# One layer step: the samples' heads, the gated heads and the key sums moved in order, and one end tile's second choice added by VectorE

## The chip, the core and the metric

The kernel runs on one core of one Trainium2 chip. The metric is device time in microseconds (us), measured from outside the program; a profiled execution also has a span, from its first to its last instruction. TensorE's instructions are PE in the profile, VectorE is DVE, ScalarE is ACT, GpSimd is POOL, and SyncE, which issues most of the DMAs, is SP (its queue: SPq).

## What is computed

One step of a decoder layer, for 512 prompt positions and 8 samples of one position each, all of width 1024. Cut to what matters here:

```python
h = rmsnorm(x, ln1_g)
u, va, q, k, v = split(h @ w_in)                    # 512 columns each; q and k are rotated
a_out = u * (causal(w_s) @ rmsnorm(va) + b_s)       # gated heads, chunks of 128 positions
b_out = merged dilated attention of q, k, v         # 8 heads; samples use cached keys and values
x = x + concat(a_out, b_out) @ w_out
h = rmsnorm(x, ln2_g)
gates = top group of 4, top 2 of its 8 experts
x = x + sum over the two choices: gate * down(silu(h @ w_gate) * (h @ w_up))
y = rmsnorm(x, lnf_g)
```

## The kernel before

The rows lie in five tiles: four of the prompt (tiles 0 to 3, 128 positions each) and tile 4, the 8 samples. Every engine has a program of its own, written out by hand in the order in which it executes it; engines meet at semaphores alone. The order of the code is therefore the order of the work, and an instruction that waits holds up everything behind it on its engine.

**The projections.** The five column groups of `w_in` come in the order q, k, va, v, u, then the two halves of `w_out` (groups 5 and 6). Each group of weights arrives as four pieces of fp32. ScalarE makes the high fp16 part of a piece (`split_high(group, piece)`, line 798), VectorE the low part (`split_low`, L1134, which counts `w_split`), and TensorE multiplies in three passes (L1700). A projection of one tile is 24 matmuls into a PSUM bank `acc[n % 2]`, where n is the unit's number in `UNITS`; `free_wait` lets a unit begin only when the unit two before it has been taken out of its bank.

**The key sums.** GpSimd multiplies each sample's cached keys by its query (L693, counted by `prods`) into one buffer, and VectorE sums the products by head (`sum_prod(b)`, L1181, counted by `sums`). The product of sample b waits for the sum of sample b - 1. VectorE's program for the k group takes, tile by tile, the rotation of the keys (`rope`, L1167 to L1175), `split_low(2, t)` for the weights of the next group (va), and a key sum.

**The gated heads.** After the attention's tasks have spread their filling work, `uu[:, t]` holds the gated heads of tile t. `turn_head("sgu", t)` transposes them on TensorE (L1664), ScalarE copies the high part out (L788), VectorE the low part (`low_head`, L1121). All four prompt tiles use the same PSUM bank, so that a turn waits until VectorE has taken out the one before. `TURN_AFTER` says after which of the 32 tasks this happens: 28, 29, 30 and 31 for tiles 0 to 3.

**The samples' heads.** VectorE masks what the samples' attention gave (`heads_masked`, L1380), TensorE folds it into `fin` (L1967) and turns the samples' gated heads. ScalarE then takes, in this order: the last prompt tile's attention (`high_att`, L910), `fin` (L950), the samples' gated heads, and `split_high(6, 3)`, the last piece of all the weights. VectorE follows with the low parts, `split_low(6, 3)`, and only then `add_out(0, 0)` (L1394), which adds the first unit of the output projection to x and frees its bank.

**The output projection.** `project_out(t, half)` is a unit of 24 matmuls: 12 on the gated heads, 12 on the attention. Before, TensorE's order is: tile 0's first half, the samples' heads, tile 1's first half, tile 2's first half, and so on.

**The experts.** SyncE begins to load expert weights (`whole(0)`, L467) once `w_split` stands at 28, that is behind `split_low(6, 3)`. Sixteen pairs of experts go through seven slots of memory; results are scattered to `expert_rows` in DRAM.

**The end.** The two expert rows of every position are read back, added with their gates, squared, and normed. Tiles 4, 0 and 2 (`BY_VECTOR`) are added by VectorE. Tiles 1 and 3 (`BY_PE`) are added by TensorE in PSUM banks: x times the identity first, then each choice's rows times a diagonal of gates (L2135), two choices of two halves for each tile. ScalarE takes the squares from the banks (`square3_banks`, L1089 to L1095), VectorE norms them (`final_norm_banks`, L1636).

## Time and profile before

| | |
|---|---|
| Device time, median of 3 runs | 408.63 us (408.22 to 409.97) |
| Device time of the profiled execution | 408.46 us |
| Its span | 406.4 us |
| Mean granted TensorE clock | 0.989 |
| PE busy | 381.4 us (94%) |
| DVE, ACT, POOL busy | 216.6, 152.7, 73.5 us |

The numbers are read as follows. The span is 2.1 us shorter than the device time of the same execution, which has the start and the end of the program in it too. An engine's busy time says little by itself: what a moved instruction is worth is read from the place where an engine waits, from the row's idle time in square brackets and the releaser behind the arrow. TensorE's granted clock is a share of full speed.

### The profile page before, as it was taken

How to read it: one execution, taken by the hardware profiler on the slowest of the kernel's cores; microseconds unless marked ns; L12 is line 12 of the kernel's file. 1: busy time of each engine (PE TensorE's matmuls, PEld its weight loads, DVE VectorE, ACT ScalarE, POOL GpSimd, SP SyncE). 2: the span in 40 equal slices, each digit the busy share in tenths (PEclk: the TensorE clock that was granted, in tenths of full speed). 3: DMA queues.
4: the chain of work that ended last, by engine and by line, in shares of the span. 5: the costliest groups of instructions: out<-in, count | busy, mean ns of one | idle time of the engine just before them, and what ended most of it. 6: DMA issues, size and time to landing. Idle time of an engine off the chain costs nothing. (4 is left out here: it accounts for less than half of the span.)

```text
span 406.4 us, 6562 instructions
## 1 busy us (share of the span) xinstructions
PE 381.4 (94%) x2530; PEld 207.1 (51%) x2530; DVE 216.6 (53%) x437; ACT 152.7 (38%) x334; POOL 73.5 (18%) x60
## 2 busy tenths in 40 slices
PE   6999998999999999998899999879999999999784
PEld 5445543444444344464444567655655556564461
DVE  2988899966965574485521535832222313221194
ACT  4744311335454473447321555212231212222053
POOL 0004646400600000000000000350313233211100
PEclk9899999999999999999999999989999999999998
DMA  8994978764132257710199996999999999995395
GB/s 280 377 299 139 328 215 254 262 208 146 65 123 86 105 156 202 246 71 2 38 355 410 409 417 211 390 371 388 407 409 409 412 409 408 400 402 234 128 367 209
DMA packets 42467, 109.18 MB, mean 269 GB/s; under 512 B 7880, under 2 KB 8648, under 8 KB 42432
## 3 DMA queue, kind: packets, MB, share of 16 engines
q1 hardware_dynamic: 36288, 95.31, 64.1%
q0 software_dynamic: 5856, 12.81, 8.3%
q10 hardware_dynamic: 288, 0.59, 0.5%
q8 instruction: 22, 0.36, 0.4%
q14 instruction: 13, 0.11, 0.1%
HBM read 100.00 MB, written 16.94 MB: 288 GB/s over the span
## 5 line engine op out<-in xcount | busy, mean ns | idle before, releaser
L1700 PE MATMUL bank<-weights_split,tokens_split 128*128 128x512 f16 x576 | 132.6, 381 | 3.0 <-DVE tokens_split L1121 1.6
L1700 PEld LDWEIGHTS bank<-weights_split,tokens_split 128*128 128x128 f16 x576 | 54.8, 98 | 72.6 <-issue 9.4
L693 POOL TENSOR_TENSOR big<-big,middle 128x1536 f32<-128x1536 f32 x8 | 28.4, 3547 | 72.7 <-DMA middle<-sample_q 37.0
L2072 PE MATMUL bank<-big,tokens_split 128*64 128x256 f32 x320 | 38.4, 395 | 0.4 <-ACT tokens_split L1035 0.3
L1577 DVE TENSOR_TENSOR middle<-bank,middle 128x128 f32<-128x128 f32 x16 | 4.7, 292 | 54.3 <-ACT middle L1040 54.3
L743 POOL DMA_INDIRECT expert_rows<-weights_split,middle x16 | 16.0, 1002 | 76.3 <-PE bank L2058 50.4
L2072 PEld LDWEIGHTS bank<-big,tokens_split 128*64 128x64 f32 x320 | 22.8, 141 | 13.2 <-issue 2.7
L1134 DVE SCALAR_TENSOR_TENSOR weights_split<-middle,weights_split 128x1024 f16<-128x1024 f32 x16 | 25.6, 1624 | 1.4 <-ACT weights_split L798 1.2
L905 ACT ACTIVATE middle<-bank 128x128 f32<-128x128 f32 (+3 forms) x32 | 13.9, 434 | 32.3 <-PE bank L1794 32.2
L1040 ACT ACTIVATE middle<-bank 128x128 f32<-128x128 f32 x16 | 4.4, 278 | 55.7 <-PE bank L2072 55.7
L709 POOL DMA_DIRECT2D h_rows<-middle x5 | 2.7, 542 | 119.2 <-ACT middle L995 119.2
L1700 PE MATMUL bank<-weights_split,big 128*128 128x512 f16 x96 | 22.0, 379 | 0.0
L1584 DVE COPY weights_split<-bank 128x512 f32<-128x512 f32 x16 | 11.1, 692 | 19.2 <-PE bank L2091 16.8
L1394 DVE SCALAR_TENSOR_TENSOR x<-bank,x 128x512 f32<-128x512 f32 (+1 forms) x10 | 6.9, 689 | 27.0 <-PE bank L1700 25.1
L1227 DVE CUSTOM_DVE_ANT_0 middle<-bank,big 128x128 f32<-128x128 f32 (+3 forms) x32 | 15.4, 485 | 9.3 <-PE bank L1786 9.1
L2009 PE MATMUL bank<-half_consts 128*128 128x256 f16 x176 | 19.9, 273 | 0.0
L2091 PE MATMUL bank<-big,middle 128*64 128x512 f32 x80 | 19.0, 595 | 0.6 <-ACT middle L1045 0.6
L1052 ACT ACTIVATE weights_split<-bank 128x512 f32<-128x512 f32 x16 | 9.6, 598 | 24.2 <-PE bank L2091 21.9
L2009 PEld LDWEIGHTS bank<-half_consts 128*128 128x128 f16 x176 | 17.1, 98 | 2.5 <-issue 0.6
L897 ACT ACTIVATE middle<-middle,negm 128x128 f32<-128x128 f32 (+3 forms) x32 | 17.8, 555 | 0.0
L798 ACT ACTIVATE weights_split<-middle 128x1024 f16<-128x1024 f32 x16 | 16.3, 1049 | 2.1 <-DMA middle<-in_w_in 2.1
L1134 DVE SCALAR_TENSOR_TENSOR weights_split<-big,weights_split 128x1024 f16<-128x1024 f32 x12 | 14.7, 1223 | 4.2 <-ACT weights_split L798 4.2
(218 smaller groups left out, 575.7 us busy)
## 6 DMA issues: line engine op xcount, KB each, us to landing
big<-in_w_gate SPq DMA_DIRECT2D x10, 1024.0 KB, 11.8
big<-in_w_up SPq DMA_DIRECT2D x10, 1024.0 KB, 15.9
big<-in_w_down SPq DMA_DIRECT2D x10, 1024.0 KB, 17.8
middle<-in_w_in SPq DMA_DIRECT2D x16, 512.0 KB, 6.7
big<-in_cache_win_k SPq DMA_DIRECT2D x24, 256.0 KB, 4.4
middle<-in_cache_win_v SPq DMA_DIRECT2D x24, 256.0 KB, 4.4
big<-in_w_out SPq DMA_DIRECT2D x8, 512.0 KB, 7.3
big<-expert_rows SPq DMA_DIRECT2D x8, 512.0 KB, 8.2
```

The source lines that it names most:

```text
L693: nc.gpsimd.tensor_tensor(prod[:, :, :], kring[:, b % 2], qb[:, b % 2, :].unsqueeze(1).to_broadcast([P, NPAT, W]), ALU.mult).then_inc(prod ...
L743: nc.gpsimd.indirect_dma_start(out=y2_dram, out_offset=bass.IndirectOffsetOnAxis(ap=index, axis=0), in_=yrow[:, b, :], in_offset=None, bou ...
L798: nc.scalar.activation(wg[:, n % 2, 0, 2 * i:2 * i + 2, :], pieces(n)[i], ACT.Copy, scale=W_UP).then_inc(w_high, 1)
L897: nc.scalar.activation(rows, rows, ACT.Exp, scale=-1.0, bias=negm[:, n:n + 1], accum_out=den[:, n:n + 1]).then_inc(exp_done, 1)
L905: nc.scalar.activation(pt_sb[:, n % 2, 0:width], ptb[:, 0:width], ACT.Copy).then_inc(pt_copied, 1)
L1134: V.scalar_tensor_tensor(out=wg[:, n % 2, 1, 2 * i:2 * i + 2, :], in0=pieces(n)[i], scalar=W_UP, in1=wg[:, n % 2, 0, 2 * i:2 * i + 2, :], ...
L1227: V.tensor_tensor_reduce(out=sp_sb[:, n % 4, 0:width], in0=sbk[n % 2][:, 0:width], in1=mask[:, (3 - i) * P:4 * P], scale=-SCALE, scalar=3. ...
L1584: V.tensor_copy(yrow[:, b, 512:1024], (acc, tp)[b][1][:, :]).then_inc(y_d, 1)
L1700: ins = T.matmul(out, (hT if rows is None else rows)[:, high_low, k if rows is None else k - 4, tokens], wg[:, place, part, k, columns], s ...
L2009: T.matmul(sbk[1][:, 0:2 * P], before_h, half_consts[:, :, :], start=True, stop=True)
L2072: ins = T.matmul((ptb, ovb)[b][e * CAP:(e + 1) * CAP, 0:2 * FE], xT[:, b, k, e * CAP:(e + 1) * CAP], places[slot][:, 0:2, e, k * FE:(k + 1 ...
L2091: ins = T.matmul((acc, tp)[b][half][e * CAP:(e + 1) * CAP, :], hidT[:, b, e * CAP:(e + 1) * CAP], places[slot][:, 2, e, half * 512:(half + ...
```

## The change

There are four edits. Nothing is added to the arithmetic or removed from it, but for the second choice of tile 3, which another engine adds.

1. **Key sums.** The sums of samples 4 and 5 leave the key tiles' loop: sample 4's now stands behind the samples' own key rotation, sample 5's in the next loop, behind `split_low(3, 1)`.
2. **Gated heads.** The turns of tiles 0, 1, 2 move from the tasks 28, 29, 30 to 29, 30, 31; tile 3's follows after the last task, on TensorE, ScalarE and VectorE.
3. **Samples' heads.** TensorE now does the first half of the output projection of tile 1 (`project_out(1, 0)`) before the samples' heads, and not after them.
4. **The end.** SyncE reads the rows of tile 1 (first and second choice) before those of tile 3. TensorE adds both choices of tile 1, then the first choice of tile 3. The second choice of tile 3 is added by VectorE (`add_second`): two instructions that read the bank and the rows and write `x_end`; the squares and the last norm of tile 3 then read `x_end`.

```diff
-TURN_AFTER = {28: ("sgu", 0), 29: ("sgu", 1), 30: ("sgu", 2), 31: ("sgu", 3)}
+TURN_AFTER = {29: ("sgu", 0), 30: ("sgu", 1), 31: ("sgu", 2)}
...
-            for k in range(2):
-                for t in BY_PE:
+            for t in BY_PE:
+                for k in range(2):
                     read_rows(sp, t, k)
...
+            turn_head("sgu", NT - 2)
             high_att(NT - 2)
             act.wait_ge(fin_ready, 1)
...
-                    act.wait_ge(rows_gated, 2 * i + half + 1)
-                    nc.scalar.activation(hflat[:, half * 512:(half + 1) * 512], (acc, tp)[i][half][:, :], ACT.Square,
+                    if i == 0:
+                        act.wait_ge(rows_gated, half + 1)
+                    else:
+                        act.wait_ge(mixed, NT - len(BY_PE) + half + 1)
+                    summed = acc[half][:, :] if i == 0 else x_end[:, t, half * 512:(half + 1) * 512]
+                    nc.scalar.activation(hflat[:, half * 512:(half + 1) * 512], summed, ACT.Square,
...
-                if t < 3:
+                if t < 2:
                     sum_prod(2 + t)
-            sum_prod(5)
+            sum_prod(4)
...
                     split_low(3, t)
+                if t == 1:
+                    sum_prod(5)
...
+            low_head("sgu", NT - 2)
             left(dve, ("u", NT - 1))
             V.tensor_tensor(us, us, tmp8, ALU.mult).then_inc(sgu_s_ready, 1)
...
+            def add_second(t):
+                i = BY_PE.index(t)
+                dve.wait_ge(second_in[i], 16)
+                for half in range(2):
+                    at = slice(half * 512, (half + 1) * 512)
+                    dve.wait_ge(rows_gated, 2 * i + half + 1)
+                    V.scalar_tensor_tensor(out=x_end[:, t, at], in0=rows[:, t, 1, at], scalar=gates[:, 1, t:t + 1],
+                                           in1=(acc, tp)[i][half][:, :], op0=ALU.mult, op1=ALU.add).then_inc(mixed, 1)
...
             final_norm(2)
+            add_second(3)
             final_norm_banks(1, 1)
             final_norm_banks(3, 2)
...
+            turn_head("sgu", NT - 2)
             project_out(0, 0, range(4, KD))
+            project_out(1, 0)
             pe.wait_ge(heads_masked, 1)
...
             turns(("sgu", NT - 1), quarter(uu[0:NS, 4]))
-            project_out(1, 0)
             project_out(2, 0)
...
-            for k in range(2):
-                for i, t in enumerate(BY_PE):
-                    pe.wait_ge(rows_in[t] if k == 0 else second_in[i], 16)
-                    for half in range(2):
...
+            for i, k in ((0, 0), (0, 1), (1, 0)):
+                t = BY_PE[i]
+                pe.wait_ge(rows_in[t] if k == 0 else second_in[i], 16)
+                for half in range(2):
```

Three places show how the rows stand. The line numbers of the kernel after are some 20 higher from the middle of the file on: its matmuls of the projections are L1720, its transposes L1684.

The first place is TensorE behind the attention's last task: `64x128` rows are the last heads' values, `128x128` from `big` the turn of a gated tile, `128x512` the output projection, `128x8` the samples' heads. Before, it has these rows:

```order
L1808 MATMUL bank<-middle,big 64x128 [waits pt_copied]
L1808 MATMUL bank<-middle,big 64x128 x7
L1664 MATMUL bank<-ident,big 128x128 [waits tp_free_vector,acc_free_vector]
L1664 MATMUL bank<-ident,big 128x128 x3
L1700 MATMUL bank<-weights_split,big 128x512 [waits att_low]
L1700 MATMUL bank<-weights_split,big 128x512 x11
L1967 MATMUL bank<-small,big 128x8 [waits heads_masked]
L1967 MATMUL bank<-small,big 128x8 x3
L1664 MATMUL bank<-ident,big 128x8 [waits tp_free_scalar,sgu_s_ready]
L1664 MATMUL bank<-ident,big 128x8 x3
L1700 MATMUL bank<-weights_split,tokens_split 128x512 [waits tp_free_vector,w_split,acc_free_scalar]
L1700 MATMUL bank<-weights_split,tokens_split 128x512 x11
```

In the kernel before, the samples' heads follow tile 0's unit, and tile 1's unit follows them. The changed kernel has, in the same place:

```order
L1684 MATMUL bank<-ident,big 128x128 [waits tp_free_vector,acc_free_vector]
L1684 MATMUL bank<-ident,big 128x128 x3
L1684 MATMUL bank<-ident,big 128x128 [waits tp_free_vector,acc_free_vector]
L1684 MATMUL bank<-ident,big 128x128 x3
L1720 MATMUL bank<-weights_split,big 128x512 [waits att_low]
L1720 MATMUL bank<-weights_split,big 128x512 x11
L1720 MATMUL bank<-weights_split,tokens_split 128x512 [waits tp_free_vector,w_split,acc_free_scalar]
L1720 MATMUL bank<-weights_split,tokens_split 128x512 x11
L1720 MATMUL bank<-weights_split,big 128x512 [waits att_low]
L1720 MATMUL bank<-weights_split,big 128x512 x11
L1989 MATMUL bank<-small,big 128x8 [waits heads_masked]
L1989 MATMUL bank<-small,big 128x8 x3
```

The turn of the last gated tile stands directly behind the one before it, and the 24 matmuls of tile 1's unit stand ahead of the samples' heads. Directly behind the samples' heads the changed kernel goes on with the samples' turn and tile 2's unit:

```order
L1684 MATMUL bank<-ident,big 128x8 [waits tp_free_scalar,sgu_s_ready]
L1684 MATMUL bank<-ident,big 128x8 x3
L1720 MATMUL bank<-weights_split,tokens_split 128x512 [waits tp_free_vector,w_split,acc_free_vector]
L1720 MATMUL bank<-weights_split,tokens_split 128x512 x11
L1720 MATMUL bank<-weights_split,big 128x512 [waits att_low]
```

Tile 2's unit, with its wait for `acc_free_vector`, has the same place as before, but it now follows the samples' turn and no longer a unit of 24 matmuls.

The second place is VectorE at the same time, in the changed kernel: the last attention tile's low part, the low parts of `fin` (`128x4x8`) and of the samples' gated heads, the last piece of weights, and the first addition of the output projection.

```order
L1247 SCALAR_TENSOR_TENSOR big<-bank,big 128x4x128 [waits att_high]
L1391 SCALAR_TENSOR_TENSOR tokens_split<-bank,tokens_split 128x4x8 [waits fin_high]
L1126 SCALAR_TENSOR_TENSOR tokens_split<-bank,tokens_split 128x4x8 [waits turn_high]
L1139 SCALAR_TENSOR_TENSOR weights_split<-big,weights_split 128x1024 [waits w_high]
L1438 MEMSET middle 128x36 [waits pv_done]
L1402 SCALAR_TENSOR_TENSOR x<-bank,x 128x512 [waits acc_ready,vector_step]
```

This row of six is as it was before; the first row that waits for `fin_high` now waits for a later place of TensorE's program.

The third place is VectorE in the key tiles' loop, where `sT<-big` is a key sum, `weights_split` a piece of weights, and `8x512` the samples' key rotation. Before, it has these rows:

```order
L1175 TENSOR_TENSOR big<-big,bank 128x512 [waits acc_free_vector]
L1134 SCALAR_TENSOR_TENSOR weights_split<-middle,weights_split 128x1024 [waits w_high,k_ready]
L1181 TENSOR_REDUCE sT<-big 128x3x8 [waits prods]
L1167 TENSOR_TENSOR big<-bank,big 128x512 [waits acc_ready]
L1168 TENSOR_TENSOR bank<-bank,big 128x8x32
L1169 TENSOR_TENSOR bank<-bank,big 128x8x32
L1175 TENSOR_TENSOR big<-big,bank 128x512 [waits acc_free_vector]
L1134 SCALAR_TENSOR_TENSOR weights_split<-middle,weights_split 128x1024 [waits w_high,k_ready]
L1167 TENSOR_TENSOR big<-bank,big 8x512 [waits sample_sum]
L1168 TENSOR_TENSOR bank<-bank,big 8x8x32
L1169 TENSOR_TENSOR bank<-bank,big 8x8x32
L1175 TENSOR_TENSOR big<-big,bank 8x512 [waits vector_step]
```

In the kernel before, a key sum stands between two tiles' work. The changed kernel has, from the same row on:

```order
L1180 TENSOR_TENSOR big<-big,bank 128x512 [waits acc_free_vector]
L1139 SCALAR_TENSOR_TENSOR weights_split<-middle,weights_split 128x1024 [waits w_high,k_ready]
L1172 TENSOR_TENSOR big<-bank,big 128x512 [waits acc_ready]
L1173 TENSOR_TENSOR bank<-bank,big 128x8x32
L1174 TENSOR_TENSOR bank<-bank,big 128x8x32
L1180 TENSOR_TENSOR big<-big,bank 128x512 [waits acc_free_vector]
L1139 SCALAR_TENSOR_TENSOR weights_split<-middle,weights_split 128x1024 [waits w_high,k_ready]
L1172 TENSOR_TENSOR big<-bank,big 8x512 [waits sample_sum]
L1173 TENSOR_TENSOR bank<-bank,big 8x8x32
L1174 TENSOR_TENSOR bank<-bank,big 8x8x32
L1180 TENSOR_TENSOR big<-big,bank 8x512 [waits vector_step]
L1186 TENSOR_REDUCE sT<-big 128x3x8 [waits prods,k_ready]
```

The sum of sample 4 has moved behind the samples' rotation; that of sample 5, which stood there, has moved thirteen rows further on.

## Rows read from the trace of the kernel before

**Rows 1.** The page, part 1: busy us, share of the span, instructions of each engine.
```profile
PE 381.4 (94%) x2530; PEld 207.1 (51%) x2530; DVE 216.6 (53%) x437; ACT 152.7 (38%) x334; POOL 73.5 (18%) x60
```

**Rows 2.** Timeline of VectorE, 64 to 72 us: start, us, engine, line, operation [idle before].
```profile
64.87 1.74 DVE L1181 TENSOR_REDUCE sT<-big 128x24 f32<-128x1536 f32 x1
66.53 0.68 DVE L1167 TENSOR_TENSOR big<-bank,big 128x512 f32<-128x512 f32 x1
...
68.63 2.64 DVE L1134 SCALAR_TENSOR_TENSOR weights_split<-middle,weights_split 128x1024 f16<-128x1024 f32 x1
```

**Rows 3.** Timeline of PE, 59 to 73 us: third and fourth key tile, first gated tile.
```profile
59.27 5.35 PE L1700 MATMUL bank<-weights_split,tokens_split 128*128 128x512 f16 x24
...
65.95 4.06 PE L1700 MATMUL bank<-weights_split,tokens_split 128*128 128x512 f16 x18
71.33 1.47 PE L1700 MATMUL bank<-weights_split,tokens_split 128*128 128x512 f16 x6 [1.33 <-DVE weights_split L1134]
```

**Rows 4.** Timeline of PE, 187 to 209 us: turns, output projection, samples' heads.
```profile
187.42 0.66 PE L1664 MATMUL bank<-ident,big 128*128 128x128 f32 x4
...
189.64 0.63 PE L1664 MATMUL bank<-ident,big 128*128 128x128 f32 x4 [1.13 <-DVE tokens_split L1121]
...
194.52 0.66 PE L1664 MATMUL bank<-ident,big 128*128 128x128 f32 x4
195.02 2.75 PE L1700 MATMUL bank<-weights_split,big 128*128 128x512 f16 x12
199.32 1.06 PE L1967 MATMUL bank<-small,big 128*128 128x8 f32 x8 [1.55 <-DVE big L1380]
...
200.65 2.76 PE L1700 MATMUL bank<-weights_split,tokens_split 128*128 128x512 f16 x12
...
205.84 2.75 PE L1700 MATMUL bank<-weights_split,tokens_split 128*128 128x512 f16 x12
```

**Rows 5.** Timeline of ScalarE and VectorE, 200 to 204 us: what follows the samples' heads.
```profile
200.42 0.20 ACT L950 ACTIVATE tokens_split<-bank 128x32 f16<-128x32 f32 x1 [3.11 <-PE bank L1967]
...
200.91 1.05 ACT L798 ACTIVATE weights_split<-big 128x1024 f16<-128x1024 f32 x1
...
201.99 1.22 DVE L1134 SCALAR_TENSOR_TENSOR weights_split<-big,weights_split 128x1024 f16<-128x1024 f32 x1 [0.75 <-ACT weights_split L798]
...
203.29 0.69 DVE L1394 SCALAR_TENSOR_TENSOR x<-bank,x 128x512 f32<-128x512 f32 x1
```

**Rows 6.** Timeline of SyncE, 203 us: the first of the experts' loads.
```profile
203.31 0.38 SPq L467 DMA_DIRECT2D big<-in_w_gate  x1
```

**Rows 7.** Timeline of PE, 269 to 289 us: the experts' first matmuls, and a later pair's.
```profile
269.41 1.09 PE L2058 MATMUL bank<-ident,tokens_split 128*128 128x128 f32 x8 [1.88 <-DMA tokens_split<-h_rows,middle]
270.75 5.36 PE L2072 MATMUL bank<-big,tokens_split 128*64 128x256 f32 x32 [0.25 <-ACT tokens_split L1035]
...
285.01 3.67 PE L2072 MATMUL bank<-big,tokens_split 128*64 128x256 f32 x32
```

**Rows 8.** Timeline of PE, 378 us: the end tiles' first matmuls.
```profile
378.64 3.67 PE L2127 MATMUL bank<-big,ident 128*128 128x512 f32 x8 [2.42 <-DMA big<-tokens_between]
```

**Rows 9.** Stretches: us, busy us of each engine, granted clock (PEclk), DMA share.
```profile
245.00:250.00 5.00, 5.00 (x35) 3.02 (x33) 2.62 (x6) 2.35 (x6) 0.52 (x1) 1.00 0.31 109
272.00:273.00 1.00, 1.00 (x8) 0.58 (x6) 0.00 (x0) 0.00 (x0) 0.26 (x1) 0.50 1.06 422
377.00:378.00 1.00, 0.00 (x0) 0.00 (x0) 0.28 (x1) 0.18 (x1) 0.00 (x0) 1.00 0.44 156
```

**Rows 10.** Timeline of the end, 393 to 404 us: gated sums, squares, last norms.
```profile
393.82 7.11 PE L2135 MATMUL bank<-big,middle 128*128 128x512 f32 x16 [1.68 <-DMA big<-expert_rows]
...
398.39 0.60 ACT L1089 ACTIVATE tokens_split<-bank 128x512 f32<-128x512 f32 x1 [1.77 <-PE bank L2135]
...
400.34 0.17 DVE L1623 RECIPROCAL stat<-stat 128x1 f32<-128x1 f32 x1 [2.20 <-ACT stat L1095]
...
402.34 1.41 DVE L1636 SCALAR_TENSOR_TENSOR big<-bank,stat,big 128x512 f32<-128x512 f32 x2
```

More of the change, by code:

```diff
@@ L1635, in final_norm_banks @@
                     at = slice(half * 512, (half + 1) * 512)
-                    ins = V.scalar_tensor_tensor(out=x_end[:, t, at], in0=(acc, tp)[BY_PE.index(t)][half][:, :],
+                    summed = acc[half][:, :] if t == BY_PE[0] else x_end[:, t, at]
+                    ins = V.scalar_tensor_tensor(out=x_end[:, t, at], in0=summed,
                                                  scalar=v, in1=gain_end[:, at], op0=ALU.mult, op1=ALU.mult)
@@ L2130, in _ @@
             pe.wait_ge(diags_set, 2 * len(BY_PE))
-            for k in range(2):
-                for i, t in enumerate(BY_PE):
-                    pe.wait_ge(rows_in[t] if k == 0 else second_in[i], 16)
-                    for half in range(2):
-                        ins = T.matmul((acc, tp)[i][half][:, :], gate_diag[:, i, k], rows[:, t, k, half * 512:(half + 1) * 512],
-                                       start=False, stop=k == 1)
-                        if k == 1:
-                            ins.then_inc(rows_gated, 1)
+            for i, k in ((0, 0), (0, 1), (1, 0)):
+                t = BY_PE[i]
+                pe.wait_ge(rows_in[t] if k == 0 else second_in[i], 16)
+                for half in range(2):
+                    ins = T.matmul((acc, tp)[i][half][:, :], gate_diag[:, i, k], rows[:, t, k, half * 512:(half + 1) * 512],
+                                   start=False, stop=k + i == 1)
+                    if k + i == 1:
+                        ins.then_inc(rows_gated, 1)
 def scattered(n, b):
```

## Prediction

> **What bounds the kernel now.** I read the page's busy times first: TensorE is busy for 381.4 us, 94% of the span [rows 1]. So almost everything that moves the end moves it by adding a wait to TensorE's program or by taking one out, and the places to read are the few in which a PE row has idle time in brackets. A change on another engine counts only through such a place, or behind TensorE's last matmul. The change touches three of them. At 71 us the first gated tile stops for 1.33 us until VectorE has split a piece of weights [rows 3]. Around 188 to 200 us a turn waits 1.13 us for its bank, and the samples' heads wait 1.55 us for VectorE's masked heads [rows 4]. At the end TensorE's gated sums release a chain on ScalarE and VectorE, which finishes the span [rows 10]. From 205.84 us on TensorE goes through the output projection, so a delay there reaches the routing and the experts whole.
>
> **Key sums: 1.3 us less.** The piece that TensorE lacks at 71 us is split at 68.63 us, behind the third key tile's sum (64.87 us, 1.74 us) and the fourth tile's rotation (66.53 us) [rows 2]. Without the sum the rotation can begin at 64.87, since the fourth tile's matmuls begin at 59.27 and take 5.35 us [rows 3]. All that follows is 66.53 - 64.87 = 1.66 us earlier, and the split, which now ends at 68.63 + 2.64 = 71.27, ends at 69.6. TensorE finishes its first 18 matmuls at 65.95 + 4.06 = 70.0 [rows 3], so the whole 1.33 us goes. The sum isn't free, only moved: 1.74 us of VectorE stand behind the samples' rotation, and GpSimd's next product, and through it the next cached keys and the last piece of the v weights in SyncE's queue, come some microseconds later. I cost that at nothing: the same total of VectorE's work lies ahead of the first gated tile's squares, and the pieces of v are first needed behind four gated tiles of 5.35 us each. If that cover were gone, the price would be at most the gain. The term's bounds are 0 and -1.33 us; I take -1.33, because its row names the instruction that moves.
>
> **Gated heads: nothing.** I write times as in the trace of before, and take the 1.33 us off at the end. Taking a turn out of the stream moves what follows up by 195.02 - 194.52 = 0.50 us [rows 4]. The last turn inside the loop then begins at 194.02 and ends 0.66 us later, at 194.68. Tile 3's turn follows with nothing between, and needs the same bank: ScalarE's and VectorE's copies must be done first. The rows show what such a pair costs: from the end of one turn, 187.42 + 0.66 = 188.08, to the start of the next, 189.64, 1.56 us [rows 4]. So tile 3's turn begins at 196.24 and tile 0's second dozen of matmuls at 196.74. A unit of 24 takes 205.84 - 200.65 = 5.19 us, a dozen 2.60 [rows 4]. Tile 1's unit begins at 199.34 and ends at 204.53. The wait of 1.55 us at the samples' heads is gone, since tile 1's unit gives VectorE 5.19 us for the masking; a new one of 1.56 us has come. The two cancel.
>
> **Samples' heads: 3.4 us more.** This is the term that decides. Before, the samples' heads begin at 199.32, and tile 1's unit behind them, 5.19 us long, covers a chain on two other engines: ScalarE copies `fin` (200.42) and splits the last piece of weights (200.91, 1.05 us), VectorE takes the low part (201.99, 1.22 us) and only then adds the first projection unit (203.29, 0.69 us), which frees its bank [rows 5]. That ends at 203.98, 4.66 us behind the start of the samples' heads. Tile 2's unit, which wants that bank, begins at 205.84 without a wait [rows 4]. In the changed kernel the cover stands ahead of the samples' heads. They begin at 204.53, and with the samples' turn take 200.65 - 199.32 = 1.33 us, to 205.86. The chain behind them is the same and in the same order, so that the bank is free at 204.53 + 4.66 = 209.2. TensorE has nothing else to do and stands for 3.3 us; tile 2's unit begins 209.2 - 205.84 = 3.4 us late. The addition has had its matmuls since 199.3: it waits only because it stands behind the split in VectorE's queue.
>
> The same split releases the experts' first load, at 203.31 [rows 6], which comes 204.53 - 199.32 = 5.2 us later. I cost that at nothing: in the stretch 245 to 250 us the DMA share is 0.31 [rows 9], so that 0.69 x 5 = 3.5 us of it are idle ahead of the next loads, and these wait for TensorE, which is 3.4 us later itself. Together that covers 5.2.
>
> **The clock: 1.3 us more.** A wait of TensorE can cost more than its length. Behind the wait of 1.88 us ahead of the experts, and another of 0.25, the granted clock is 0.50 at 272 us, that is 1.2 GHz [rows 7, 9], and 32 matmuls take 5.36 us where a later pair's take 3.67: 1.69 us [rows 7]. Behind the wait of 2.42 us at 378 us it stays at 1.00, 2.4 GHz, even while TensorE stands [rows 8, 9]. The new wait, 3.3 us, is longer than both and begins behind rows of 8 columns, so I take it for nearer to the first. [...] I take 1.3, between 0.85 and 1.69. The Trainium skill ("TensorE: Matmul & The Clock Gate", the part on what is actually happening) says that the throttled state is the default and that activity releases it; by that the fall is to be expected here and the sum is with this term, while by the row at 378 us it is without. The trace agrees at 272 us and not at 378 us.
>
> **The end: 0.6 us less.** The 16 gated matmuls begin at 393.82 and take 7.11 us, 0.44 each [rows 10]. ScalarE's first square begins at 398.39, when tile 1's first half has had its second choice, behind ten of them. With tile 1 first, six do: its squares begin four matmuls, 1.7 us, sooner, at 396.7, and its root is ready before 398.7. Tile 3's first choice is complete in its first half behind ten matmuls, at 398.4, and VectorE, idle for 2.20 us ahead of 400.34, adds the second choice there. The price of such an addition is not in the trace at this place; the nearest rows are an addition from a bank at 0.69 [rows 5] and a norm at 1.41 / 2 = 0.7 [rows 10]. The second half ends near 400.0, its square and root on ScalarE near 401.0. VectorE then has tile 1's norm, to 401.6, and tile 3's, 0.2 + 1.41 us, to 403.15. Before, it ends at 402.34 + 1.41 = 403.75. VectorE is now the bound, and 0.6 us is what is left. Bounds: 0 (the halves are added late) to -0.9.
>
> **The sum.** -1.33 + 3.35 - 0.6 + 1.3 = 2.7 us on the profiled execution's own 408.46 us (span 406.4 and 2.1 around it): 411.2 us. The median of the runs shown is 408.63, 0.2 above that execution, which the range takes in.
>
> **The rivals.**
> *The clock stays up.* For it: the row at 378 us. Against it: the length of the wait. Time: 408.46 + 1.4 = 409.9 us.
> *A fall elsewhere goes away.* What follows the wait meets the experts' start at another moment, and the fall at 272 us may not come, 1.69 us less: 411.2 - 1.7 = 409.5 us.
> *The stall doesn't form*, so that the change is faster. It would need the bank to be free by 205.9, that is, the chain of rows 5 to be hidden as before. For it speaks only that VectorE and ScalarE are otherwise idle there; against it that neither may pass its wait for the samples' heads. The point from which it decides is a chain under 1.3 us instead of 4.66. Time: 408.46 - 1.33 - 0.6 = 406.5 us.
> *The experts' loads come too late.* If the idle DMA time at 245 us isn't to be had, since stores or other loads fill it, the 5.2 us exceed TensorE's delay by 1.8: 413.0 us.
>
> **How the numbers follow.** About 0.5%, 2 us, is what a measurement of this kernel can tell from no change; faster is below 406.6, slower above 410.7. The forecast, with a fall of 0.85 to 1.69 us at the new wait, gives 410.7 to 411.6: 0.50. The clock stays up: 0.25. The fall at 272 us goes: 0.12. No stall: 0.06. Loads too late: 0.07. Slower is then 0.48 of the forecast and 0.07, 0.55; same 0.25 + 0.12 + 0.02 = 0.39; faster 0.06. The range leaves out the stall that doesn't form and most of the late loads, and takes in the bounds of the key sums and the end: 409.0 to 412.2 us.
>
> **What would show it.** The PE row of the first gated tile at 70 us has no idle time ahead of its last six matmuls. Ahead of tile 3's turn stands a wait of 1.5 us on VectorE's low part. The samples' heads begin without a wait. Tile 2's first unit carries the largest new wait, 3.3 us, released by VectorE's addition, and the clock is 0.50 in one of the stretches behind it. The experts' first load is issued near 203.3 + 5.2 - 1.3 = 207.2 us. At the end VectorE has no gap ahead of tile 1's norm. I am wrong if tile 2's unit has no wait, if the wait at 70 us is still there or has only moved to the v tiles, or if PE rows of the experts begin to wait for weights.

## The result, and the profile after

The changed kernel takes 410.56 us (median; 409.66 to 411.93), the kernel before beside it 408.37 (407.02 to 411.13): a ratio of 1.0045, 95% interval 1.0028 to 1.0062, so some 1.8 us (1.1 to 2.5) more. On another occasion the ratio was 1.0049 (1.0029 to 1.0070). It is slower, within the forecast's range, 0.6 us below the forecast. The executions of one kernel spread over 2 us and more, and a profile is one of them: this one is of an execution of 411.87 us (span 409.8), 1.3 above the median, and a second one below is of 410.16.

The first line of the page after, to be held against [rows 1], gives engine, busy time, share of the span and number of instructions:

```profile
PE 381.8 (93%) x2526; PEld 207.2 (51%) x2526; DVE 216.8 (53%) x439; ACT 153.1 (37%) x334; POOL 73.2 (18%) x60
```

TensorE is 0.4 us busier, while the span is 3.4 us longer: what came, on balance, is waiting. The balance hides that some rows grew and others shrank, as the rows below show. TensorE's rows after at the first two of the prediction's three places follow (start, length, line, tiles, shape, count, idle time before and its releaser):

```profile
65.98 5.35 PE L1720 MATMUL bank<-weights_split,tokens_split 128*128 128x512 f16 x24
71.17 1.04 PE L1684 MATMUL bank<-ident,big 128*128 128x128 f32 x8
...
194.84 0.63 PE L1684 MATMUL bank<-ident,big 128*128 128x128 f32 x4 [1.56 <-DVE tokens_split L1126]
195.30 2.75 PE L1720 MATMUL bank<-weights_split,big 128*128 128x512 f16 x12
197.89 2.75 PE L1720 MATMUL bank<-weights_split,tokens_split 128*128 128x512 f16 x12
...
203.07 0.95 PE L1989 MATMUL bank<-small,big 128*128 128x8 f32 x8
203.96 0.41 PE L1684 MATMUL bank<-ident,big 8*128 8x8 f32 x4
207.69 5.18 PE L1720 MATMUL bank<-weights_split,tokens_split 128*128 128x512 f16 x12 [3.32 <-DVE x L1402]
212.70 2.75 PE L1720 MATMUL bank<-weights_split,big 128*128 128x512 f16 x12
```

Against [rows 3], the 24 matmuls run through without the wait of 1.33 us, and the next turns begin at 71.17 instead of 72.64, for which the kernel before has this row:

```profile
72.64 1.04 PE L1664 MATMUL bank<-ident,big 128*128 128x128 f32 x8
```

Against [rows 4], the wait of 1.55 us ahead of the samples' heads is gone and one of 1.56 stands ahead of tile 3's turn. Tile 2's first unit has the new wait, 3.32 us. It begins 207.69 - 205.84 = 1.85 us later than before, which is 3.32 - 1.47, and its second dozen 212.70 - 208.43 = 4.27 later: the first dozen has lost another 2.4 us. The other engines at that place, after, against [rows 5] and [rows 6]:

```profile
204.06 0.20 ACT L951 ACTIVATE tokens_split<-bank 128x32 f16<-128x32 f32 x1 [7.42 <-PE bank L1989]
204.56 1.05 ACT L798 ACTIVATE weights_split<-big 128x1024 f16<-128x1024 f32 x1
205.64 1.23 DVE L1139 SCALAR_TENSOR_TENSOR weights_split<-big,weights_split 128x1024 f16<-128x1024 f32 x1 [0.75 <-ACT weights_split L798]
206.94 1.29 DVE L1402 SCALAR_TENSOR_TENSOR x<-bank,x 128x512 f32<-128x512 f32 x2
206.95 0.38 SPq L467 DMA_DIRECT2D big<-in_w_gate  x1
```

It is the same chain, copy, high part, low part, and last the addition that frees the bank. The addition's matmuls had been done since 197.9. The dozen's 2.4 us are in the windows of single us (busy time of PE, PEld, DVE, ACT, POOL, then the granted clock, the DMA share, GB/s), which answer to [rows 9]:

```profile
205.00:206.00 1.00, 0.00 (x0) 0.00 (x0) 0.36 (x1) 0.60 (x1) 0.00 (x0) 0.89 0.48 61
206.00:207.00 1.00, 0.00 (x0) 0.00 (x0) 0.96 (x3) 0.00 (x0) 0.00 (x0) 0.50 0.96 352
212.00:213.00 1.00, 1.00 (x5) 0.41 (x4) 0.00 (x0) 0.00 (x0) 0.00 (x0) 0.69 1.06 438
276.00:277.00 1.00, 1.00 (x12) 0.69 (x10) 0.00 (x0) 0.00 (x0) 0.13 (x1) 1.00 1.02 406
```

The clock falls to 0.50, 1.2 GHz, while TensorE still stands, and comes back during the 213th us. In the experts' first 32 matmuls, where it was 0.50 before (at 272 us), it is 1.00 (at 276 us). TensorE in the experts' stretch and behind it, after, against [rows 7] and [rows 8]:

```profile
274.62 3.67 PE L2093 MATMUL bank<-big,tokens_split 128*64 128x256 f32 x32 [0.25 <-ACT tokens_split L1036]
...
371.85 3.67 PE L2093 MATMUL bank<-big,tokens_split 128*64 128x256 f32 x32 [1.24 <-DMA big<-in_w_up]
...
382.63 5.37 PE L2148 MATMUL bank<-big,ident 128*128 128x512 f32 x8 [2.60 <-DMA big<-tokens_between]
```

The first 32 matmuls take 3.67 us where they took 5.36. But the last pair now waits 1.24 us for weights, and x times the identity, 3.67 us before, takes 5.37. That fall costs at most 0.3 us at the end: the gated sums begin at 397.70, 11.48 us behind SyncE's first read of the rows (386.22), and where TensorE waits for the rows they begin 11.2 to 11.5 behind it. The end, after, against [rows 10]:

```profile
402.33 1.53 DVE L1635 SCALAR_TENSOR_TENSOR big<-big,middle,bank 128x512 f32<-128x512 f32 x2 [0.41 <-PE bank L2156]
403.98 1.41 DVE L1655 SCALAR_TENSOR_TENSOR big<-bank,stat,big 128x512 f32<-128x512 f32 x2
405.49 1.42 DVE L1655 SCALAR_TENSOR_TENSOR big<-big,stat 128x512 f32<-128x512 f32 x2
```

VectorE has no gap ahead of tile 1's norm any more, and it ends at 405.49 + 1.42 = 406.91, against 403.75 before.

Three times sum this up. S is SyncE's issue of the first expert load that stands behind the stores of x in its queue, and so behind TensorE's output projection (before, the stores are issued from 224.94 to 249.42). R is its first read of the expert rows. E is the end of VectorE's last norm. For the kernel before, then after:

```profile
249.46 0.43 SPq L470 DMA_DIRECT2D big<-in_w_down  x1
382.66 5.03 SPq L475 DMA_DIRECT2D big<-expert_rows  x10
```

```profile
253.73 0.43 SPq L470 DMA_DIRECT2D big<-in_w_down  x1
386.22 4.89 SPq L475 DMA_DIRECT2D big<-expert_rows  x10
```

S is 4.27 us later, R - S is 0.71 shorter (132.49 for 133.20), E - R 0.40 shorter (20.69 for 21.09): 3.16 us in this profile.

### The profile page after: what moved, and what is told of

It is laid out like the page before. It is cut to its first block, busy times and chain, and to the rows that moved or that the text cites. A ratio compares the mean times of both kernels' runs of the same rounds, so it can differ in the third digit from the quotient of the medians.

```text
span 409.8 us, 6557 instructions
## 1 busy us (share of the span) xinstructions
PE 381.8 (93%) x2526; PEld 207.2 (51%) x2526; DVE 216.8 (53%) x439; ACT 153.1 (37%) x334; POOL 73.2 (18%) x60
## 4 chain that ended last, share of the span: by engine, by line
PE 83%; DMA 8%; DVE 3%; issue 2%; SPq 2%; ACT 1%; DVEq 0%; POOL 0%; ACTq 0%; POOLq 0%
PE bank L1720 36%; PE bank L2093 11%; PE bank L2112 5%; DMA big<-tokens_between 4%; PE bank L1684 4%; PE bank L2030 3%; PE bank L1806 3%; PE bank L1814 3%; PE bank L2079 3%; PE bank L1828 3%; PE bank L1743 2%; PE bank L1973 2%; DMA tokens_split<-h_rows,middle 2%; PE bank L1861 2%; DMA middle<-in_w_in 2%
## 5 line engine op out<-in xcount | busy, mean ns | idle before, releaser
L1720 PE MATMUL bank<-weights_split,tokens_split 128*128 128x512 f16 x576 | 135.1, 387 | 5.0 <-DVE x L1402 3.3
L1720 PEld LDWEIGHTS bank<-weights_split,tokens_split 128*128 128x128 f16 x576 | 55.4, 99 | 76.2 <-issue 12.4
L2093 PE MATMUL bank<-big,tokens_split 128*64 128x256 f32 x320 | 36.7, 382 | 1.6 <-DMA big<-in_w_up 1.2
L1139 DVE SCALAR_TENSOR_TENSOR weights_split<-middle,weights_split 128x1024 f16<-128x1024 f32 x16 | 24.5, 1560 | 1.4 <-ACT weights_split L798 1.2
L1720 PE MATMUL bank<-weights_split,big 128*128 128x512 f16 x96 | 22.0, 379 | 0.0
L1684 PE MATMUL bank<-ident,big 128*128 128x128 f32 (+1 forms) x92 | 12.9, 275 | 4.9 <-DVE tokens_split L1126 2.7
```

The source lines that it names most:

```text
L1139: V.scalar_tensor_tensor(out=wg[:, n % 2, 1, 2 * i:2 * i + 2, :], in0=pieces(n)[i], scalar=W_UP, in1=wg[:, n % 2, 0, 2 * i:2 * i + 2, :], ...
L1684: ins = T.transpose(tp[bank][:, c * m:(c + 1) * m], src, ident[0:m, 0:m])
L1720: ins = T.matmul(out, (hT if rows is None else rows)[:, high_low, k if rows is None else k - 4, tokens], wg[:, place, part, k, columns], s ...
L2093: ins = T.matmul((ptb, ovb)[b][e * CAP:(e + 1) * CAP, 0:2 * FE], xT[:, b, k, e * CAP:(e + 1) * CAP], places[slot][:, 0:2, e, k * FE:(k + 1 ...
```

## The experiments

The first theory was that the order of VectorE's program makes the whole loss: the addition that frees the bank stands behind work that waits for the samples' heads. The rivals were the late expert loads, and the clock alone. The table has every kernel's S, R - S and E - R from its profile, and its ratio to the kernel before, measured beside it.

| kernel | S | R - S | E - R | E | ratio (95%) |
|---|---|---|---|---|---|
| before | 249.46 | 133.20 | 21.09 | 403.75 | 1 |
| after | 253.73 | 132.49 | 20.69 | 406.91 | 1.0045 (1.0028 to 1.0062) |
| after, again | 252.18 | 132.50 | 20.51 | 405.19 | 1.0049 (1.0029 to 1.0070) |
| after, heads undone | 247.88 | 132.40 | 20.69 | 400.97 | 0.9940 (0.9915 to 0.9964) |
| before + heads | 253.32 | 132.61 | 21.58 | 407.51 | 1.0076 (1.0044 to 1.0108) |
| after, addition first | 247.14 | 133.07 | 20.61 | 400.82 | 0.9932 (0.9907 to 0.9956) |
| after, wait filled | 251.00 | 132.39 | 22.08 | 405.47 | 1.0035 (1.0013 to 1.0058) |
| before + key sums | 250.55 | 132.30 | 23.04 | 405.89 | 0.9988 (0.9958 to 1.0018) |
| before + turns | 249.94 | 132.23 | 21.13 | 403.30 | 0.9978 (0.9961 to 0.9995) |
| before + end | 248.75 | 132.24 | 20.53 | 401.52 | 0.9989 (0.9963 to 1.0016) |
| after, addition and split first | 247.09 | 132.93 | 20.50 | 400.52 | 0.9915 (0.9897 to 0.9934) |
| addition first, end filled | 247.52 | 132.42 | 22.46 | 402.40 | 0.9972 (0.9949 to 0.9994) |
| the same, gather filled too | 247.59 | 132.26 | 22.55 | 402.40 | 0.9970 (0.9951 to 0.9989) |
| wait and end filled | 252.55 | 132.79 | 23.55 | 408.89 | 1.0063 (1.0036 to 1.0090) |

One profile is one execution, and S has in it what that execution lost before the change acts at all. TensorE's first gated tile begins at 65.95 before [rows 3] and at 65.98 after, but elsewhere at 65.15 to 67.20, for instance with the wait filled and with the addition first:

```profile
65.67 5.35 PE L1720 MATMUL bank<-weights_split,tokens_split 128*128 128x512 f16 x24
65.18 5.35 PE L1722 MATMUL bank<-weights_split,tokens_split 128*128 128x512 f16 x24
```

Counted from that row, S is 183.51 before, 187.75 after, 187.03 in the second profile after (from 65.15), 185.33 with the wait filled and 181.96 with the addition first. So the fall of the clock is worth 187.75 - 185.33 = 2.42 us and in the second profile 1.70, and the wait 185.33 - 181.96 = 3.37, which is what their rows say; without either, the change gains 1.55 us up to S.

### The samples' heads undone

```diff
             project_out(0, 0, range(4, KD))
-            project_out(1, 0)
             pe.wait_ge(heads_masked, 1)
...
             turns(("sgu", NT - 1), quarter(uu[0:NS, 4]))
+            project_out(1, 0)
             project_out(2, 0)
```

> The changed kernel with the samples' heads put back ahead of tile 1's unit; key sums, turns and end as changed. Theory (the cost is the wait of 3.3 us at tile 2's unit and the clock that falls behind it): both go, the clock is 1.00 at 205 to 213 us, no PE row there waits over 0.5 us, and what is left is -1.3 from the key sums and -0.5 from the end: 406.5 us beside a before of 408.4. Rival (the turns' new wait of 1.56 us or the moved key sums carry the cost): the time stays at 409.5 or more.

405.89 us, for 408.64 of the kernel before. TensorE's row at tile 2's first unit has no idle time:

```profile
204.26 2.75 PE L1720 MATMUL bank<-weights_split,tokens_split 128*128 128x512 f16 x12
```

Without this one edit the other three gain 0.6%. So this edit is what makes the kernel slower.

### The samples' heads alone

The same edit the other way round, in the kernel before.

> The kernel before with nothing but the samples' heads moved behind tile 1's unit. Theory: the wait of 1.55 us ahead of the samples' heads goes, a wait of 3.3 us on VectorE's first addition comes, so tile 2's unit begins 1.8 us late, and the clock falls behind it for 0.85 to 2.4 us more: 410.2 us without a fall, 411 to 412.6 with one, beside 408.4. Rival (the cost needs the later turns): same as before within 0.5 us.

412.04 us, 0.76% more. The wait is there, to the hundredth as in the changed kernel, and behind it a fall that is a little longer (5.30 us for 5.18):

```profile
207.11 5.30 PE L1700 MATMUL bank<-weights_split,tokens_split 128*128 128x512 f16 x12 [3.32 <-DVE x L1394]
```

### VectorE's addition ahead of its wait

In the changed kernel; TensorE's order stays, VectorE's program is written otherwise:

```diff
+            dve.wait_ge(pv_done, len(TWOS))
+            step(V.memset(L[:, NT - 1, :], 0.0))
+            add_out(0, 0)
             dve.wait_ge(fin_high, 1)
...
             split_low(6, 3)
```

The three lines leave their old place behind `split_low(6, 3)`.

> The changed kernel with one thing moved: VectorE does the first addition of the output projection ahead of the low part of the samples' heads and not behind the last piece of weights. Theory: the bank is free before TensorE asks for it, the wait at tile 2's unit is under 0.2 us, the clock stays 1.00, and the time is 406.5 us if the experts' loads, which still begin some 5 us later than before, are covered by idle DMA time. Rival (the loads are not covered): the same rows at the projection, but PE waits for experts' weights at the last pairs, 1 to 2 us, and the time is 407.5 to 408.3 us.

405.92 us, the same as with the edit undone. The unit follows the samples' turn without a wait:

```profile
203.16 0.41 PE L1686 MATMUL bank<-ident,big 8*128 8x8 f32 x4
203.51 2.76 PE L1722 MATMUL bank<-weights_split,tokens_split 128*128 128x512 f16 x12
```

That settles the cause. The samples' heads may stand where the change puts them; what costs is the order of VectorE's program, in which the addition stands too late. The experts' first load is still late here, at 206.16, and E is within 0.3 us of the next run's, in which that load is early; that speaks against the rival.

### The addition and the last split ahead of the wait

As before, and also `split_high(6, 3)` on ScalarE and `split_low(6, 3)` on VectorE ahead of their waits for the samples' heads, so that the loads are free to start.

```diff
             turn_head("sgu", NT - 2)
             high_att(NT - 2)
+            split_high(6, 3)
             act.wait_ge(fin_ready, 1)
...
             turn_head("sgu", NT - 1)
-            split_high(6, 3)
...
+            add_out(0, 0)
+            split_low(6, 3)
             dve.wait_ge(fin_high, 1)
```

> The changed kernel with VectorE's addition and both halves of the last weight split moved ahead of the wait for the samples' heads, so that the experts' first load is issued near 200 us instead of 206.2. My theory: no gain over the addition moved alone (405.9): the slots are full before the stores of x are done, the stream then stands idle until S, and R - S is 132.2 to 133.2 as in every kernel so far; 405.6 to 406.2. Rival: the earlier loads shorten the experts' stretch, R - S is under 131.5, and the time is 0.7 us or more below 405.9.

405.61 us, ratio 0.9915, where the addition alone gave 0.9932; the intervals overlap. The first load is issued 6.3 us earlier than with the addition alone, at 199.83, and S and E are 0.05 and 0.30 us earlier. SyncE's first load, and the DMA share (next to last) of the stretch in which S lies:

```profile
199.83 0.38 SPq L467 DMA_DIRECT2D big<-in_w_gate  x1
...
245.00:250.00 5.00, 5.00 (x54) 4.09 (x52) 2.93 (x5) 2.32 (x8) 0.52 (x1) 1.00 0.54 164
```

and the same stretch with the addition alone moved:

```profile
245.00:250.00 5.00, 5.00 (x54) 4.09 (x52) 2.92 (x5) 2.28 (x7) 0.52 (x1) 1.00 1.03 417
```

Loads that start earlier end in idle DMA time around S; loads that start later use that time up. Of all the kernels that ran, the best are this one, the addition alone and the heads undone, within each other's intervals.

### The wait filled with idle matmuls

TensorE gets 28 matmuls that nobody reads at the place where it waits in the changed kernel.

```diff
             turns(("sgu", NT - 1), quarter(uu[0:NS, 4]))
+            keep_on(28)
             project_out(2, 0)
```

> The changed kernel with 28 matmuls of 256 columns, whose result nobody reads, put where TensorE waits for the bank (28 x 0.11 = 3.1 us). It measures the clock apart from the wait: the wait's length stays, TensorE doesn't stand. Theory (part of the cost is the clock): the granted clock stays 1.00, tile 2's first dozen takes 2.75 us and not 5.18, and the median falls by 0.8 to 2.4 us below the changed kernel's 410.6, to 408.2 to 409.8. Rival (the wait alone costs): 410.6, unchanged.

410.35 us: mostly a miss, 0.4 to 0.6 us better than the changed kernel by the ratios, which is less than the intervals can tell, though the clock does stay up:

```profile
203.98 3.23 PE L1987 MATMUL bank<-half_consts 128*128 128x256 f16 x28
207.37 2.76 PE L1720 MATMUL bank<-weights_split,tokens_split 128*128 128x512 f16 x12 [0.16 <-DVE x L1402]
...
379.99 6.68 PE L2149 MATMUL bank<-big,ident 128*128 128x512 f32 x8 [3.12 <-DMA big<-tokens_between]
386.50 9.99 PE L1987 MATMUL bank<-half_consts 128*128 128x256 f16 x90
396.33 5.32 PE L2157 MATMUL bank<-big,middle 128*128 128x512 f32 x12
```

S is 2.73 us earlier than in the profile after and 1.18 earlier than in the second one, so the clock's share did arrive there (0.31 of the 2.73 was there at the first gated tile). In this profile it is spent at the end. Another fall makes the 8 matmuls of x times the identity take 6.68 us, the 90 idle ones behind them end at 396.3, 12.9 us behind R, and the gated sums start only then; where they wait for their rows they start 11.2 to 11.5 behind R. E - R is 22.08 for 20.5 to 20.7.

### The wait and the end filled

To take that fall away, 24 more idle matmuls ahead of x times the identity.

```diff
             work(0)
             more = pe.value_load(flag[0:1, 0:1], min_val=0, max_val=1)
...
+            keep_on(24)
             pe.wait_ge(y_a, PAIRS)
             pe.wait_ge(y_d, PAIRS)
```

> The changed kernel with the wait at tile 2's unit filled by 28 idle matmuls, as in the run before, and with 24 more, 2.6 us, where TensorE waits for the last scattered results ahead of x times the identity. Three times are read: S, when SyncE issues the first expert load behind the stores of x (251.0 in the run with one fill), R, when it issues the first read of the expert rows, and E, the end of VectorE's last norm. My theory: the one fill did keep the clock up and S came sooner, but a longer fall at x times the identity (8 matmuls in 6.68 us for 3.67) pushed the gated sums behind the rows' arrival, and E - R grew from 20.6 to 22.1. With this second fill the 8 matmuls take 3.67 us, E - R is back at 20.5 to 20.8, R - S stays at 132.2 to 132.6, and the median is 0.7 to 1.4 us below that of the kernel with one fill, 409.0 to 409.7. Rival: the gain was lost ahead of R, and E - R stays near 22: 410.3 again.

411.60 us: a miss; E - R grew to 23.55, in a profile of an execution of 413.87 us, 2.3 above the median. The fill didn't fill the wait; the next run shows why.

### The end filled, with the addition first

> The changed kernel with VectorE's addition moved ahead of its wait for the samples' heads, and the 24 idle matmuls ahead of x times the identity alone. My theory: nothing or up to 0.5 us less than with the addition moved alone (405.9): there, in the profile, the gated sums began at 391.68 as the rows arrived, so that a fall of 1.7 us was just covered; only executions with a longer fall gain. R - S stays at 133.1 if the clock falls at the experts' start. Rival: the idle matmuls themselves come late, and x times the identity is pushed behind the rows: +0.5 us.

407.59 us, by the ratios 0.4% worse than with the addition alone (0.9972 for 0.9932; the intervals just meet): the rival. TensorE's rows show why:

```profile
375.82 4.34 PE L2032 MATMUL bank<-half_consts 128*128 128x256 f16 x24 [2.31 <-issue]
379.99 3.60 PE L2151 MATMUL bank<-big,ident 128*128 128x512 f32 x8
393.25 5.32 PE L2159 MATMUL bank<-big,middle 128*128 128x512 f32 x12
```

The idle time of 2.31 us stands ahead of the fill, with "issue" as its releaser. So TensorE isn't waiting for x there, as the rows with `tokens_between` say, but in its own program, somewhere in the reading of `flag` and the branch on it that follow the last expert; which of the two, was not tried. The fill then meets the fall itself, 4.34 us for 24 where 28 took 3.23, and pushes the gated sums from 391.68 to 393.25. E - R grows by 22.46 - 20.61 = 1.85. The two fills fail in their aim but bear out the account of the run with one fill: once TensorE's idle matmuls end later than the rows arrive, each us of theirs is one of the end.

### The gather filled too

As the last, and `keep_on(46)` for `keep_on(30)` ahead of the first gathered tokens.

> As the run with the addition first and the end filled, and 46 instead of 30 idle matmuls ahead of the first gathered tokens, so that TensorE waits for them 0.2 us instead of 2.06. My theory: the clock stays up at the experts' start, the first 32 matmuls take 3.67 us instead of 5.24, but the stretch is bound by the stream of expert weights, so that R - S goes only from 133.1 to 132.3, and the time is 0.7 us less: near 405.2. A wait for weights (in_w_up) at the last pair takes the rest. Rival: the whole 1.57 us arrives at the end, near 404.3; or nothing, 405.9.

407.90 us, the same as without it, where 405.2 was expected: a miss. The wait for the first tokens is gone, but the second gather now comes 0.95 us late, and the kernel it is compared with has no fall at the experts' start in its profile either (3.67 us). So this run doesn't price the fall.

### The key sums, the turns and the end, each alone

Each is one edit of the change in the kernel before.

> The kernel before with the first edit alone: the key sums of samples 4 and 5 moved. My theory: the whole wait of 1.33 us at 71 us goes, nothing behind it gives it back, so the time is 1.3 us below that of the kernel before (about 407.3 where that has 408.6), and the PE row of the output projection's first unit begins 1.3 to 1.5 us sooner. Rival 1: TensorE comes sooner to a later wait on the same weights or the same banks, and the sum of waits up to 250 us is what it was: 0. Rival 2: the gain reaches the experts, but the expert loads or the scattered rows then end last, and less than 0.5 us is left at the end.

409.27 us, ratio 0.9988: the time expected is missed. The row is right: the turns behind the first gated tile begin at 70.49 for 72.64. Of these 2.15 us, 0.65 were there as the tile began (65.30 for 65.95), so that the edit gives 1.50. But here the clock falls behind the samples' heads, at a wait of the same 1.55 us as in the kernel before, which had no fall there:

```profile
197.17 1.29 PE L1969 MATMUL bank<-small,big 128*128 128x8 f32 x8 [1.55 <-DVE big L1382]
198.39 0.59 PE L1666 MATMUL bank<-ident,big 8*128 8x8 f32 x4
198.91 5.30 PE L1702 MATMUL bank<-weights_split,tokens_split 128*128 128x512 f16 x12
204.01 3.09 PE L1702 MATMUL bank<-weights_split,big 128*128 128x512 f16 x12
```

The two dozens take 206.93 - 198.91 = 8.02 us for 5.19, and 2.8 us are lost; S is 1.09 later than before. A second fall ahead of the end (8 matmuls in 6.50 us) makes E - R 23.04. In this profile, of an execution 1.3 us above the median, the clock takes back more than the edit gives.

> The kernel before with the second edit alone: the turns of the gated heads one task later, tile 3's behind the last task, samples' heads still ahead of tile 1's unit. My theory: a new wait of 1.56 us on VectorE's low part ahead of tile 3's turn; the wait of 1.55 us at the samples' heads goes, since their masking has had that time; the sum is 0, -0.3 to +0.3 us. Rival: the 1.55 us at the samples' heads stay as well, since what they wait for stands behind tile 3's low part in VectorE's program; then the kernel is 1.0 to 1.6 us slower.

408.31 us, for 408.89 of the kernel before. The waits are as expected:

```profile
196.51 0.63 PE L1666 MATMUL bank<-ident,big 128*128 128x128 f32 x4 [1.56 <-DVE tokens_split L1122]
...
199.80 1.06 PE L1970 MATMUL bank<-small,big 128*128 128x8 f32 x8
```

The samples' heads begin at 199.80 for 199.32, of which 0.22 were there at 71 us already. The two waits cancel to 0.3 us, the wrong way; the interval's 0.2 to 1.6 us of gain can't come from them. In the profile S is 0.48 later and R - S 0.97 shorter, with no fall at the experts' start. Whether that is the rule in this kernel stays open.

> The kernel before with the fourth edit alone: tile 1's two choices first, tile 3's second choice added by VectorE. My theory: from VectorE's first addition of the rows to the end of the span 0.4 to 0.6 us less (18.5 us in the kernel before, 18.1 in the changed one), and the time 0.4 to 0.6 us less. Rival: the rows of tile 3 that VectorE adds, or tile 1's that TensorE adds first, arrive later than the engines come to them, since the reads stand in a queue in another order; then the end is where it was or later, 0 to +0.5 us.

408.11 us, ratio 0.9989, an interval too wide for half a us. The profile has it: E - R is 20.53 for 21.09, 0.56 less. SyncE's reads in the other order delay nothing.

### The changed kernel again

> The changed kernel once more, on the same chip and beside the same runs of the kernel before as the three edits alone, and for a second profile. My theory: 1.5 to 2.2 us above the kernel before; the wait of 3.3 us at tile 2's first unit is there again, since it comes from the order of VectorE's program. Where the profile shows no fall of the clock behind that wait, tile 2's first dozen of matmuls takes 2.75 us instead of 5.18, and the execution is at the lower end of its runs, near 410.2; where it shows the fall, near 411.8. Rival: the fall is there in both, and what sets the two levels of the times is another fall, at the experts' start or ahead of the end.

411.69 us, ratio 1.0049. The fall is in this profile too, though the execution took 410.16 us, so the theory misses and the rival holds, in part:

```profile
206.87 4.45 PE L1720 MATMUL bank<-weights_split,tokens_split 128*128 128x512 f16 x12 [3.32 <-DVE x L1402]
```

It begins later, when TensorE already works, and costs 4.45 - 2.75 = 1.70 us instead of 2.43. Another 0.8 us of the difference between the two profiles is there at the first gated tile (65.15 for 65.98). It comes from a third place, the first matmuls of the projections, here in the profile after and then in this one:

```profile
11.09 2.64 PE L1720 MATMUL bank<-weights_split,tokens_split 128*128 128x512 f16 x6 [1.64 <-DVE tokens_split L1126]
10.97 1.47 PE L1720 MATMUL bank<-weights_split,tokens_split 128*128 128x512 f16 x6 [1.64 <-DVE tokens_split L1126]
```

Behind the same wait the granted clock is 0.50 from 12 to 14 us in the first and 1.00 in the second. So another fall does take part in the two levels, but not at the places that the rival named: x times the identity takes 5.37 us in both, and the experts' first 32 matmuls 3.67.

## Why the prediction came out as it did

**Key sums, -1.33.** Right as a row: the wait is gone, and from the start of the first gated tile to the next turns it is 1.50 us less, after and alone. The split is ready sooner than foretold, at 67.03 + 1.22 = 68.25 and not 69.6, since GpSimd's product no longer runs beside it (last section). As a time of its own the edit couldn't be told from nothing.

**Gated heads, 0.** Right: one wait of 1.56 us for one of 1.55, in the changed kernel and alone.

**Samples' heads, +3.35.** Right, in mechanism and size: a wait of 3.32 us, released by the addition, in three profiles. Undoing the edit takes it away, the edit alone brings it, and moving the addition takes it away with the edit in place.

**The experts' first load, nothing.** Right, and for the reason given: issued at 206.95 (207.2 foretold), the late loads fall into DMA time that was idle ahead of S. After, the DMA share is still only 0.34 from 250 to 255 us, in which S lies. An issue 6.3 us earlier moved S by 0.05 us and E by 0.30.

**The clock, +1.3.** Right in sign, too small: 2.43 us, and in the second profile 1.70, for an upper end of 1.69. The step that failed is the size of this term. The 1.69 came from one fall that lay wholly within 32 matmuls at work, 0.50 from 271 to 274 us; here the clock stayed at 0.50 from 206 to 212 us, for nearly all of the 12 matmuls. No run shows the lower end, 0.85: the fall that began while TensorE stood cost 2.43 us, the one that began while it worked 1.70. The Trainium skill ("TensorE: Matmul & The Clock Gate", "What's actually happening") has the throttled state as the default, which activity releases. The trace after agrees at this place, with 0.50 in the window at 206 us with TensorE idle, and so does 1.00 where the 28 idle matmuls stood in it; the second profile after agrees less, with 1.00 through the whole wait and 0.50 only at 208 us, with TensorE at work again.

**The end, -0.6.** Right: -0.40 after, -0.58 in the second profile, -0.56 alone.

**What was left out.** The rival that the fall at the experts' start goes away came true in both profiles after, beside the forecast and not in its place. It was priced at 1.69 us and R - S is only 0.7 shorter in both. No experiment prices this fall alone: R - S is 133.1 to 133.2 in the two kernels with that fall and 132.2 to 132.9 in the twelve other profiles, whatever TensorE gained or lost ahead of it. A saturated stream of weights (DMA share 1.02 to 1.03 from 300 to 365 us) most likely sets that stretch, which no run shortened; without the fall, TensorE waits for weights at the last pair instead, 1.24 us after. So the sign that I named for my being wrong, expert rows that wait for weights, did appear, but not because the first load was late: with that load issued at 199.83 the wait is 1.40, with the heads undone (201.73) 1.25.

With the measured terms, after is S +4.27, R - S -0.71, E - R -0.40, or +3.2; in the second profile +2.72 - 0.70 - 0.58 = +1.4, which lacks the 0.8 us of the fall at 11 us. The ratios make 1.8 to 2.0, between these two; the forecast was +2.7. That it came so near is in part luck: the clock, taken too small, and the 0.7 us left out partly cancel. Whether the kernel is slower by over 0.5%, the interval doesn't tell.

## What to carry to other kernels

When a step moves on one engine, list for every other engine what it has queued behind its wait for that step: an addition that had been ready for 9 us kept a bank because it stood behind a wait that had nothing to do with it, and moving it on VectorE turned 0.45% slower into 0.7% faster. Find the points at which the stages meet (here S and R): a gain counts if it moves such a point, and between S and R all fourteen profiles took 132.2 to 133.2 us. To compare two profiles, count from a row ahead of the change: the executions here differ by some 2 us before it. Before filling a wait with idle work, make sure of what the engine waits for; a fill behind the wait is only more work.

## What the runs showed of the hardware

- The length of a wait doesn't tell whether TensorE's clock falls. Behind 1.55 us ahead of the samples' heads it fell in one kernel (2.8 us lost) and not in the kernel before. At x times the identity, 8 matmuls took 5.37 us behind 2.46 us of idle time, and 3.67 behind 3.05 with the heads undone:

```profile
377.16 3.67 PE L2148 MATMUL bank<-big,ident 128*128 128x512 f32 x8 [3.05 <-issue]
```

- The same kernel at the same place lost 1.70 and 2.43 us to the clock in two executions, and behind the same wait of 1.64 us at 11 us its clock fell in one of them and not in the other.
- A releaser can mislead: the same wait is put down to `tokens_between` in some profiles and to "issue" in others; the idle matmuls put between the branch and the wait for x showed that it is over before that wait is reached.
- VectorE's split of a piece takes 2.64 us where a product on GpSimd still runs as it begins, and 1.22 where none does. After, a product and two splits:

```profile
60.49 3.44 POOL L693 TENSOR_TENSOR big<-big,middle 128x1536 f32<-128x1536 f32 x1 [2.89 <-DVE sT L1186]
62.37 2.64 DVE L1139 SCALAR_TENSOR_TENSOR weights_split<-middle,weights_split 128x1024 f16<-128x1024 f32 x1
...
67.03 1.22 DVE L1139 SCALAR_TENSOR_TENSOR weights_split<-middle,weights_split 128x1024 f16<-128x1024 f32 x1
```

The first split ends at 65.01, 1.08 us behind the product's end at 63.93; in the kernel before, the split of [rows 2] ends at 71.27, again 1.08 behind a product that runs from 66.75 to 70.19.
